# DMA transposes in place of TensorE transposes in a streaming-encoder block

## The edit

The four x tiles of blocks 2 and 3 and the keys of blocks 1, 2 and 3 go from SBUF to SBUF by `dma_start_transpose` on SyncE's queue; TensorE's transposes and ScalarE's copies for them are gone. Blocks 0 and 1 of x and block 0 of the keys stay on TensorE. `GF` of a block waits for all four of its tiles. `normalise` of the third and fourth tile moves ahead of the mix, and writes to the `em` buffers.

```diff
+        def xn_home(t):
+            return xn[t % 2][:] if t < 8 or t % 4 < 2 else em[t % 2][:].bitcast(BF16)
...
+            def transpose_x(t):
+                sp.wait_ge(v_xn, t + 1)
+                if t % 4 == 0:
+                    sp.wait_ge(ps.full, ps.get((GZB, t // 4 - 2, 3))[1])
+                i = t % 4
+                sp.dma_start_transpose(out=hT[t // 4 % 2][:, :, i * 128:(i + 1) * 128],
+                                       in_=xn_home(t)).then_inc(d_hT[i], 16)
+            def transpose_k(j, h):
+                if h == 0:
+                    sp.wait_ge(sx.full, sx.get(("u", j - 1, 3))[1])
+                sp.wait_ge(v_kinv, 4 * j + h + 1)
+                sp.dma_start_transpose(out=ktok[:, :, h * 128:(h + 1) * 128],
+                                       in_=kinv[:, h, :]).then_inc(d_kt[h], 16)
...
                 load_xo(j, 2)
+                if j + 1 < NB:
+                    for h in range(4):
+                        transpose_k(j + 1, h)
                 load_xo(j, 0)
                 load_xo(j, 1)
+                if j + 2 < NB:
+                    for i in range(4):
+                        transpose_x(4 * j + 8 + i)
                 load_xo(j, 3)
                 for i in range(4):
                     store(j, i)
...
@@ pe_program: inproj, update, the loop @@
-                    for t in (4 * j + 2, 4 * j + 3):
+                    for t in range(4 * j + (2 if j == 1 else 0), 4 * j + 4):
                         pe.wait_ge(*hT_ready(t))
...
-                pe.wait_ge(a_kt, 4 * j + i + 1)
+                if j == 0:
+                    pe.wait_ge(a_kt, i + 1)
+                elif i == 0:
+                    for h in range(4):
+                        pe.wait_ge(d_kt[h], 16 * j)
...
-                    if j:
-                        k_tokens(j, i)
                     inproj(j + 1, GF, i)
...
-                    if j + 2 < NB:
-                        transposes(4 * j + 8 + i)
                     outproj(j, i, 0)
                     outproj(j, i, 1)
...
@@ dve_program, the loop @@
                 head_norm(j, 3)
+                if j + 2 < NB:
+                    normalise(4 * j + 10)
                 conv_norm(j, 3)
+                if j + 2 < NB:
+                    normalise(4 * j + 11)
                 for k in z_order(j):
                     mix(j, k)
-                if j + 2 < NB:
-                    normalise(4 * j + 10)
                 residual(4 * j)
-                if j + 2 < NB:
-                    normalise(4 * j + 11)
```

More of the change, by code:

```diff
@@ L135, in build_nc @@
         d_out = [sem(f"d_out{i}") for i in range(4)]
+        d_hT = [sem(f"d_hT{i}") for i in range(4)]
+        d_kt = [sem(f"d_kt{h}") for h in range(4)]
         d_wo = sem("d_wo")
@@ L175, in x_ring @@
         def x_ring(t):
-            return (tr, ob, sx, sx)[t % 4] if t < 8 else tr
+            return (tr, ob, sx, sx)[t % 4]
+        def xn_home(t):
+            return xn[t % 2][:] if t < 8 or t % 4 < 2 else em[t % 2][:].bitcast(BF16)
         def o_ring(j, i):
@@ L189, in hT_ready @@
                 return (v_hT if t % 2 else a_hT), t // 2 + 1
-            return a_hT, t - 3
+            return d_hT[t % 4], 16 * (t // 4 - 1)
         def read(key):
@@ L257, in transposes @@
                     ins = pe.transpose(out[:, d * 128:(d + 1) * 128],
-                                       xn[t % 2][:, d * 128:(d + 1) * 128], ident)
+                                       xn_home(t)[:, d * 128:(d + 1) * 128], ident)
                 ins.then_inc(ring.full, 1)
@@ L340, in scores @@
                     pe.wait_ge(v_q, 4 * j + 4)
+                    pe.wait_ge(v_kinv, 4 * j + 4)
                 for h in range(4):
@@ L473, in pe_program @@
             j = NB - 1
-            k_tokens(j, 0)
             inproj(j, GU, 0)
-            k_tokens(j, 1)
             inproj(j, GGC, 0)
-            k_tokens(j, 2)
             inproj(j, GGB, 0)
-            k_tokens(j, 3)
             scores(j, 0)
@@ L721, in act_program @@
                 for i in range(4):
-                    if j:
-                        copy_k(j, i)
                     if j and i == 1:
@@ L772, in act_program @@
                     silu(j, k)
-                if j + 2 < NB:
-                    copy_hT(4 * j + 8)
-                    copy_hT(4 * j + 9)
                 square_out(4 * j)
-                if j + 2 < NB:
-                    copy_hT(4 * j + 10)
                 square_out(4 * j + 1)
-                if j + 2 < NB:
-                    copy_hT(4 * j + 11)
                 square_out(4 * j + 2)
             j = NB - 1
-            copy_k(j, 0)
             copy_u(j, 0)
             square_out(4 * j - 1)
-            copy_k(j, 1)
-            copy_k(j, 2)
-            copy_k(j, 3)
             act.activation(out=pd[:, 22:23], in_=epsb[:], func=AF.Ln).then_inc(a_tab, 1)
@@ L827, in normalise @@
                     dve.wait_ge(p_rstd, t - 3)
[L828 to L831, removed]
+                prior = t - 2 if t < 10 else t - 4
+                if t >= 8 and t % 4 >= 2:
+                    dve.wait_ge(v_kinv, 4 * (t // 4) - 1 + t % 2)
+                elif 2 <= t < 10:
+                    ring = x_ring(prior)
+                    dve.wait_ge(ring.full, ring.get(("x", prior // 4, prior % 4))[1])
+                elif t >= 10:
+                    dve.wait_ge(d_hT[prior % 4], 16 * (prior // 4 - 1))
+                dve.scalar_tensor_tensor(out=xn_home(t), in0=x_tile(t), scalar=rstd[:, t:t + 1],
                                          in1=gbc[:], op0=ALU.mult, op1=ALU.mult).then_inc(v_xn, 1)
@@ L864, in k_inverse @@
                     dve.wait_ge(sx.full, sx.get(("sc", j - 1, 3))[1])
-                    dve.wait_ge(tr.full, tr.get(("k", j - 1, 3))[1])
+                    if j == 1:
+                        dve.wait_ge(tr.full, tr.get(("k", 0, 3))[1])
+                    else:
+                        dve.wait_ge(d_kt[h], 16 * (j - 1))
                 dve.scalar_tensor_tensor(out=kinv[:, h, :], in0=tt[:, h, :], scalar=1.0, in1=em[h % 2][:],
```

## What the kernel has to compute

```python
h = rmsnorm(x, norm_gain)                                # cast to bf16 in the kernel
q, f_logit, i_in, z_a, u, gate_b, gate_c, z_b = split(h @ w_in, 8)      # 512 columns each
f = lb + (1 - lb) * sigmoid(f_logit);  k = 1 - f
# group A: gated linear recurrence, 4 heads of 128, chunkwise
scores = where(causal, (q * exp(b)) @ (k * exp(-b)).T, 0)               # b = cumsum(log f)
S_t = diag(f_t) S_{t-1} + k_t v_t^T;   o_t = S_t^T q_t                  # v = i_in
o_a = grouped_rmsnorm(o, 4 heads) * silu(z_a)
# group B: short gated convolution, width 3
o_b = grouped_rmsnorm(gate_b * conv3(gate_c * u), 8 groups) * silu(z_b)
out = rmsnorm(x + concat(o_a, o_b) @ w_out, final_gain)
```

## Baseline

| | us |
|---|---|
| median of 3 runs | 362.12 (361.26 to 362.83) |
| the profiled execution | 362.05 |
| its span on the slowest core (core 6) | 360.5 |
| spans of all 8 cores | 355.1 to 360.5 |
| TensorE matmul busy, core 6 | 318.0 (88%) |
| VectorE busy, core 6 | 239.6 (66%) |
| ScalarE busy, core 6 | 228.8 (63%) |

### Its profile

The page is one execution under the profiler, slowest core; times in us unless marked ns, Lnnn a source line. Parts: engine busy times, 40 slices in busy tenths (PEclk is TensorE's granted clock), DMA queues, the critical chain, the costliest instruction groups (busy, mean ns, idle before and its releaser), DMA issues.

```text
span 360.5 us, 6533 instructions; the slowest of 8 cores (355.1 to 360.5 us)
## 1 busy us (share of the span) xinstructions
PE 318.0 (88%) x1853; PEld 163.3 (45%) x1884; DVE 239.6 (66%) x408; ACT 228.8 (63%) x437; POOL 38.9 (11%) x94
## 2 busy tenths in 40 slices
PE   0299578998999999998999999989999999986992
PEld 0289243543444555554444545544444445542440
DVE  3524870688985664789975673979756568884455
ACT  3629944796777445897686447885664245786463
POOL 8510220001110021001120010000000111000000
PEclk9999698999999999999999999999999999998997
DMA  6999999995241423500233222000103244400114
GB/s 163 228 206 223 204 184 207 191 179 97 58 118 39 138 88 137 128 1 3 71 104 100 78 118 116 2 1 3 58 0 118 61 175 129 108 1 1 60 58 175
DMA packets 10258, 37.20 MB, mean 103 GB/s; under 512 B 1264, under 2 KB 1392, under 8 KB 9456
## 3 DMA queue, kind: packets, MB, share of 16 engines
q0 software_dynamic: 3744, 14.22, 21.0%
q1 hardware_dynamic: 6336, 22.55, 19.9%
q10 hardware_dynamic: 144, 0.02, 0.0%
HBM read 38.94 MB, written 8.39 MB: 131 GB/s over the span
## 4 chain that ended last, share of the span: by engine, by line
PE 66%; DVE 11%; issue 10%; ACT 9%; DMA 2%; DVEq 1%; POOL 0%; ACTq 0%; POOLq 0%
PE ps L294 35%; PE ps L399 14%; PE ps L319 6%; DMA xa<-x 2%; DVE xn L831 2%; PE ps L273 2%; PE ps L309 2%; PE tr L257 1%; ACT Rbf L627 1%; DVE bb L847 1%; PE tr L331 1%; PE sx L342 1%; ACT sa L528 1%; ACT sx L642 1%; ACT sa L682 1%
## 5 line engine op out<-in xcount | busy, mean ns | idle before, releaser
L294 PE MATMUL ps<-hT,wg 128*128 128x512 bf16 x625 | 145.4, 382 | 4.7 <-ACT sa L682 3.8
L294 PEld LDWEIGHTS ps<-hT,wg 128*128 128x128 bf16 x640 | 61.6, 98 | 74.6 <-issue 7.6
L294 PE MATMUL ps<-hT,wp 128*128 128x512 bf16 x217 | 54.0, 398 | 5.0 <-DVE yb L949 4.5
L399 PE MATMUL ps<-wout,mixT 128*128 128x512 bf16 x249 | 56.7, 379 | 0.9 <-DVE mixT L966 0.6
L399 PEld LDWEIGHTS ps<-wout,mixT 128*128 128x128 bf16 x256 | 24.7, 98 | 29.3 <-issue 2.2
L294 PEld LDWEIGHTS ps<-hT,wp 128*128 128x128 bf16 x224 | 21.9, 101 | 30.4 <-issue 9.9
L682 ACT ACTIVATE sa<-ps 128x512 f32<-128x512 f32 x32 | 18.7, 597 | 19.1 <-PE ps L294 15.6
L319 PE MATMUL ps<-wp,hT 128*128 128x512 bf16 x96 | 22.7, 379 | 0.0
L880 DVE CAST_PREDICATED scm<-cb_sb,sx 128x512 bf16<-128x512 uint16 x16 | 10.9, 686 | 17.7 <-PE sx L342 17.7
L627 ACT ACTIVATE Rbf<-Tst,dec 128x128 bf16<-128x128 f32 x60 | 19.0, 391 | 2.5 <-DVE Tst L897 2.5
L257 PE MATMUL tr<-cb_sb,xn 128*128 128x128 bf16 x80 | 6.9, 236 | 15.0 <-DVE xn L831 14.9
(11 more groups left out here) (135 smaller groups left out, 488.0 us busy)
## 6 DMA issues: line engine op xcount, KB each, us to landing
wg<-w_g POOLq DMA_DIRECT2D x5, 1024.0 KB, 45.2
xa<-x SPq DMA_DIRECT2D x9, 512.0 KB, 5.3
bb<-x SPq DMA_DIRECT2D x8, 512.0 KB, 3.9
on<-x SPq DMA_DIRECT2D x8, 512.0 KB, 5.8
out<-on SPq DMA_DIRECT2D x8, 512.0 KB, 2.7
out<-bb SPq DMA_DIRECT2D x7, 512.0 KB, 2.7
wp<-w_p POOLq DMA_DIRECT2D x12, 256.0 KB, 18.9
wout<-w_out POOLq DMA_DIRECT2D x1, 2048.0 KB, 71.4
```

Of the source, the lines that this page charges most:

```text
L294: ins = pe.matmul(bank[:], w, hT[j % 2][:, k, :], start=(k == 0), stop=(k == 7))
L399: ins = pe.matmul(bank[:], mixT[:, k, i * 128:(i + 1) * 128], wout[:, k, hf * 512:(hf + 1) * 512], start=(n == 0), stop=(n == 7))
```

## Measured

New time over old: 0.9858, so faster.

The changed kernel takes 357.09 us (356.29 to 357.34, 4 runs) against 361.98 us (361.26 to 362.83, 4 runs): 4.9 us faster, a ratio of 0.9858 with a 95% interval of 0.9836 to 0.9881. One execution of the kernel before, with four of its cores at a mean granted clock of 0.81 to 0.82, took 415.43 us and is in no figure here.

A forecast was written before the change was run, and what follows sets the result against it. TensorE was taken to bound the kernel from one block's last z projection to the next's first projections. Savings of 3.6, 2.6 and most of 2.1 us, about 8, gave 362 - 8 + 1.5, about 355.5; predicted 356.0 us, range 352.5 to 384.

The forecast's parts named there:

- TensorE bounds the kernel from the z projections to the next block's projections: Last z projection to next block's first projections: waits are TensorE alone, so what leaves its queue leaves the span.
- Eight sets of x transposes at 0.45 us, 3.6 us: Output projections: eight sets of eight 128x128 x transposes leave TensorE's queue, 0.45 us each, saving 3.6 us.
- Keys of blocks 1 and 2, eight sets at 0.22 us, 1.8 us: Between forget projections: key transposes cost 0.22 us a set; the prediction counted twelve sets, 2.6 us.
- The last block's keys, 0.9 us, and most of 2.1 us of waiting for their copies: Last block: besides its key transposes, most of the 2.1 us TensorE waited on the copies of ktok goes.
- The normalisations ahead of the mix cost 1.5 us: Two tiles' normalisation, 1.28 us each, ahead of the mix: one fits VectorE's idle time; 0.5 to 1 us charged per loop.
- The DMA keeps up if it is as fast as plain transfers: x transposes during output projection: 1 MB has about 14 us, takes 5 to 12 us at plain rate, just fits.
- at half the slower plain rate the time is 373 us: Before blocks 2 and 3: 1 MB takes 23 us, TensorE stands still 9 us, about 373 us; no separate chance given.
- The residual load behind the transposes: SyncE's queue: the last residual load queues behind the x transposes and may cost a microsecond.
- the slow side (0.42): Whole kernel: chance 0.42 of being slower by over 0.5%, against 0.50 faster and 0.08 within it.

## Review

### Why the prediction was right on the direction and somewhat high on the gain

The main cause: in two stretches, from the output projections of blocks 0 and 1 to the projections behind them, TensorE's own queue is the chain, and the change takes transposes out of it that had cost 2.23 us each time, 4.5 us in all. Nothing replaces them there, because the DMA transposes land 5 to 6 us before they are needed. With spare transposes put back into TensorE's queue, and the DMA transposes and ScalarE's relief kept, the kernel took 361.46 us, 0.9991 of the kernel before (0.9969 to 1.0014): the whole gain gone. The forecast was 356.0 us (352.5 to 384); 357.09 us were measured.

- *TensorE bounds the kernel from the z projections to the next block's projections, so what leaves its queue leaves the span.* Right, but for the start of the output projection (next point), and shown by that run. Of ScalarE the change took 13 us of busy time, and nothing of it can be seen in the time.
- *Eight sets of x transposes at 0.45 us, 3.6 us.* The size was wrong: 2.7 us. The first set of each block stood ahead of the first output group, which has to wait for the last slice of the mix anyway; with a spare set put back there alone the stretch from one block's value projections to the next stayed at 76.53 us (76.52 with the change), with one ahead of the fourth group alone it took 76.98. Three sets of four were on the chain. The prediction read the rows of the chain as all work. Beside the first set ran a round trip from TensorE's last z projection through ScalarE and VectorE back to the output projection, and it was as long.
- *Keys of blocks 1 and 2, eight sets at 0.22 us, 1.8 us.* It fits: 2.23 us per loop is three x sets (1.35) and four key sets (0.88). No run put these sets back alone.
- *The last block's keys, 0.9 us, and most of 2.1 us of waiting for their copies.* The step that failed: with these keys put back on TensorE the kernel took 356.79 us, against 357.09, so they brought nothing that the time shows (0.17 us by the stretch). There are two errors in it. The 2.1 us were the sum of a group over the whole kernel: 1.6 us of it lie ahead of the loop, with block 0's keys, which the change leaves alone, and 0.5 us in the last block. And there TensorE is not the chain: it came to the scores of the last block 1.5 us earlier and then waited for VectorE's masked scores, which gave back all but 0.15 us. TensorE's waits for the copies in the kernel before (us, times, longest), from 45 to 60 us and from 276 us on:

```profile
PE tr L331 <- ACT ktok L582: 1.6, 2, 0.8
...
PE tr L331 <- ACT ktok L582: 0.5, 1, 0.5
```

- *The normalisations ahead of the mix cost 1.5 us.* Too much: nothing. From the first value projection of block 1 to the first output group takes 55.41 us with the change, and 55.41 before it (55.86 less the set of transposes at its end). VectorE idled 2.0 us there before the change, for ScalarE's last group norm; one normalisation runs in that time and the other ends as the mix's first input arrives, so the mix of block 1 starts 48.23 us after the value projections of block 2 (48.24 before). VectorE's idle time before the change, and the start of the mix after it:

```profile
189.69 0.69 DVE L953 TENSOR_TENSOR bb<-bb,rsc 128x512 f32<-128x512 f32 x1 [2.01 <-ACT rsc L671]
```

```profile
191.00 1.41 DVE L987 SCALAR_TENSOR_TENSOR mixT<-on,pp_sb,sa 128x512 bf16<-128x512 f32 x2
```

- *The DMA keeps up if it is as fast as plain transfers; at half the slower plain rate the time is 373 us.* The condition held: 1 MB was issued in 5.3 us and had landed after 7.9 us, within the 5 to 12 us that plain transfers of 512 KB had bounded. With every x transpose issued twice the kernel took 357.32 us. The residual load behind the transposes, feared to cost a microsecond, cost nothing: on no core of the changed kernel's trace does TensorE wait for it or for the transposes, in block 0 or in block 1. Where no row priced the transposing DMA, bounding it by plain transfers was sound, but the chance given to the slow side (0.42) was for want of a row.

That the forecast came so near is partly luck, for its errors cancelled. The terms came to 8.3 us (3.6 and 2.6 of transposes, 2.1 of waiting): 0.9 us too much for the two free x sets and 2.8 us too much for the last block leave 4.6 us, which is what the stretches add up to. Against these 3.7 us too much stood 1.5 us charged for the normalisations and not paid, and the 0.5 us by which the forecast (356.0) was set above its own sum (355.5). Measured were 4.9 us; the 0.3 us beyond the stretches lie within the interval (4.3 to 5.9 us).

### What to carry to other kernels

Work taken out of the queue of the bounding engine pays only where no other wait runs beside it: ask of each removed piece what its successor would wait for if the piece were not there. A group's wait in a profile is a sum over the whole kernel, so before it enters a sum, look in which stretch it lies and whether the change acts there. When a transfer replaces engine work, compare its landing with the first use: this one had 5 to 6 us to spare, and doubling it is a cheap way to see that: with twice the transposes 357.32 us, and the first short waits on three of eight cores.

### What the runs showed of the hardware

A DMA transpose from SBUF to SBUF of a 128x1024 bf16 tile (256 KB) took SyncE 1.22 to 1.32 us to issue on the profiled core and landed 3.2 to 4.9 us after its issue; one of 128x512 (128 KB) took 1.17 to 1.27 us and landed after 2.5 to 5.0 us there, after 2.4 to 6.6 us over all cores. Between these two sizes the issue hardly differs, and four of them (eight with the x transposes doubled) followed each other at about that pace; with the doubling, single issues on cores 0 and 3 took 2.0 and 2.1 us. For the same job the Trainium skill, "VectorE: DVE Perf Modes", section "The three transpose paths", gives 1309 ns for one 128x128 bf16 tile by this path and 390 ns by TensorE. Here SyncE issued eight such tiles in 1.3 us, with the landing times above, and TensorE took 0.45 us for eight in a stream; no run here measured one tile alone. In this trace the transposes moved in small packets. In part 3 of the page the hardware queue went from 6336 packets and 22.55 MB before to this:

```profile
q1 hardware_dynamic: 21312, 26.22, 24.7%
```

That is 14,976 more packets for 3.67 MB, 245 bytes each, and yet the share of engine time rose from 19.9% to only 24.7%.

TensorE's granted clock differed between cores of one execution in the last block. Of the changed kernel's cores, core 0 and core 1 both have 2.9 us of idle TensorE there, and then (us, busy us of each engine, granted clock, DMA), first core 0, then core 1:

```profile
324.00:328.00 4.00, 3.92 (x19) 1.81 (x20) 2.92 (x4) 1.77 (x4) 0.00 (x0) 1.00 0.00 0
```

```profile
324.00:328.00 4.00, 4.00 (x15) 1.60 (x14) 1.50 (x2) 0.63 (x3) 0.00 (x0) 0.76 0.00 0
```

On core 0 the clock stays at full speed (2.4 GHz); on core 1 part of the time is spent at the lower level, and its stretch between the last two output projections takes 61.38 us, not 59.71. The kernel before has the same two lengths, 59.88 us on three cores of the profiled execution and 61.2 to 61.6 on five; the changed kernel has 59.71 us on two and 61.4 on six. So the lower clock is not of the change's making alone, but it may have become more frequent. The mean granted clock of a core over a whole execution was 0.983 or more in 52 of 96 cases with the kernel before (12 executions), in 3 of 32 with the changed kernel (4) and in 66 of 80 with the transposes put back on TensorE as spares (10). No run here separates the cause. The cores' mean span fell by 3.9 us over the same executions (358.0 to 354.1), less than the 4.6 us of the stretches. It has to be known when cores are compared: a gain of 0.17 us in that stretch can be read only on cores with the same clock.
